# A fused decoder step: retention outer products in four row groups, low-rank products at full height

### What does this kernel compute?

```python
# retention, one token per sample: per head h and sample b
S_new = S * chunk_dec + outer(k_b, v_b)      # 128 x 128, also an output
o     = q_b @ S_new * ...
# RWKV-7 low-rank terms: LORA_DECAY = LORA_A = 64, LORA_G = 160
w_log = -softplus(-(rwkv_w0 + tanh(w_lo) @ rwkv_w2)) - 0.5     # rank 64
a     = sigmoid(rwkv_a0 + a_lo @ rwkv_a2)                      # rank 64
g     = sigmoid(g_lo) @ rwkv_g2                                # rank 160
```

### What was edited?

The decay, a-gate and second g tile of weights and the moving `lgb` become full 128-row tiles, padded with zeros, and the decay and a-gate products use all rows. The decay product and its tanh go directly behind the key section, ahead of the back half's transposes. For the samples, keys and values are written a second time into padded tiles with two columns in each group of 32, so that a transpose puts samples 2j and 2j+1 on partitions 32j and 32j+1; the block-diagonal values become 128 x 2 x 128, and four 2-row matmuls of 256 columns, in four row groups and four PSUM banks, make the outer products. VectorE updates the state in four operations instead of two.

```diff
@@ mixer, buffers
-        lgb = buf("lgb", [LORA_G - P, T])
+        lgb = buf("lgb", [P, T])
+        krx, vrx = buf("krx", [P, B // 2, 32]), buf("vrx", [P, B // 2, 32])
-        ks8 = buf("ks8", [B, 2, P])
-        vdiag = buf("vdiag", [B, B, P])
+        ks8 = buf("ks8", [P, 2, P])
+        vdiag = buf("vdiag", [P, 2, P])
+        PAIRS = B // 2
+        def by_pairs(t):
+            return t[:, TP:T].rearrange("p (j b) -> p j b", b=2)
@@ pe_pass
                 project(pe, i, U_RK, 1)
+                done(pe, "stage_lora", i)
+                bank_free(pe, i, U_W)
+                mm(pe, pj[1][:, 0:T], wst["w"][:], lwa[:], True, True).then_inc(sem("projected"), 1)
...
             if front:
-                done(pe, "stage_lora", i)
-                bank_free(pe, i, U_W)
-                mm(pe, pj[1][:, 0:T], wst["w"][0:LORA, :], lwa[0:LORA, :], True, True).then_inc(sem("projected"), 1)
                 bank_free(pe, i, U_A)
-                mm(pe, pj[0][:, 0:T], wst["w"][LORA:P, :], lwa[LORA:P, :], True, True).then_inc(sem("projected"), 1)
+                mm(pe, pj[0][:, 0:T], wst["a"][:], lwa[:], True, True).then_inc(sem("projected"), 1)
...
-                nc.tensor.transpose(M[0][0:B, 0:P], kr[:, TP:T], ident[:])
-                nc.tensor.transpose(M[0][0:B, P:2 * P], vr[:, TP:T], ident[:]).then_inc(sem("kv8_mm"), 1)
+                nc.tensor.transpose(M[0][:, 0:P], krx[:].rearrange("p j r -> p (j r)"), ident[:])
+                nc.tensor.transpose(M[0][:, P:2 * P], vrx[:].rearrange("p j r -> p (j r)"), ident[:]).then_inc(sem("kv8_mm"), 1)
...
-                vflat = vdiag[:].rearrange("b c d -> b (c d)")
-                mm(pe, M[0][:, :], ks8[:, 0, :], vflat[:, 0:512], True, True)
-                mm(pe, M[3][:, :], ks8[:, 0, :], vflat[:, 512:1024], True, True).then_inc(sem("kv_mm"), 1)
+                for j in range(PAIRS):
+                    two = slice(j * 32, j * 32 + 2)
+                    last = mm(pe, M[j][:, 0:2 * P], ks8[two, 0, :], vdiag[two].rearrange("r b d -> r (b d)"), True, True)
+                last.then_inc(sem("kv_mm"), 1)
@@ act_pass
-                A.copy(wst["w"][:], lowa[:, ci])
+                A.copy(wst["w"][0:LORA], lowa[0:LORA, ci])
+                A.copy(wst["a"][LORA:P], lowa[LORA:P, ci])
...
                 shifted(1, "k", U_RK)
+                projected(act, i, U_W)
+                A.activation(thw[:], pj[1][:, 0:T], ACT.Tanh, scale=0.5, bias=pt[:, PX["w0h"]:PX["w0h"] + 1]).then_inc(sem("w_tanh"), 1)
...
-                projected(act, i, U_W)
-                A.activation(thw[:], pj[1][:, 0:T], ACT.Tanh, scale=0.5, bias=pt[:, PX["w0h"]:PX["w0h"] + 1]).then_inc(sem("w_tanh"), 1)
...
+                A.copy(vrx[:, :, 0:2], by_pairs(pj[0]))
                 A.copy(vr[:], pj[0][:, 0:T]).then_inc(sem("v_copy"), 1)
...
-                A.copy(ks8[:], M[0][0:B, 0:2 * P].rearrange("p (n c) -> p n c", n=2)).then_inc(sem("ks8_ready"), 1)
+                A.copy(ks8[:], M[0][:, 0:2 * P].rearrange("p (n c) -> p n c", n=2)).then_inc(sem("ks8_ready"), 1)
@@ dve_pass
+                if nm == "k":
+                    V.tensor_tensor(krx[:, :, 0:2], by_pairs(ta), by_pairs(tb), add)
...
-                V.tensor_tensor(vdiag[:], ks8[:, 1:2, :].broadcast_to([B, B, P]), diag8[:], mult).then_inc(sem("vdiag_ready"), 1)
+                V.tensor_tensor(vdiag[:], ks8[:, 1:2, :].broadcast_to([P, 2, P]), pair[:].unsqueeze(2).broadcast_to([P, 2, P]), mult).then_inc(sem("vdiag_ready"), 1)
...
-                for half, bank in enumerate((M[0], M[3])):
-                    bs = slice(4 * half, 4 * half + 4)
-                    last = V.scalar_tensor_tensor(out=snew[:, bs, :], in0=sin_[:, bs, :], scalar=dcol[:, 2:3], in1=v4(bank), op0=mult, op1=add)
+                for j in range(PAIRS):
+                    bs = slice(2 * j, 2 * j + 2)
+                    last = V.scalar_tensor_tensor(out=snew[:, bs, :], in0=sin_[:, bs, :], scalar=dcol[:, 2:3],
+                                                  in1=M[j][:, 0:2 * P].rearrange("p (b v) -> p b v", b=2), op0=mult, op1=add)
                 last.then_inc(sem("snew_ready"), 1)
@@ start of the mixer's passes, GpSimd and ScalarE
+                nc.gpsimd.memset(krx[:], 0.0)
+                nc.gpsimd.memset(vrx[:], 0.0)
+                for n in ("w", "a", "gb"):
+                    nc.gpsimd.memset(wst[n][:], 0.0)
...
+                act.wait_ge(sem("mshift_zero"), 1)
```

More of the change, by code:

```diff
@@ L111, in constants @@
     out["slot"] = np.tile(np.arange(P)[None, :], (P, 1)).astype(np.float64)
[L112 to L115, removed]
+    pair = np.zeros((P, 2))
+    for b in range(2):
+        pair[b::2, b] = 1
+    out["pair"] = pair
     return {k: np.ascontiguousarray(v.astype(np.float32)) for k, v in out.items()}
@@ L250, in mixer_phase @@
         scanm = buf("scanm", [P, T])
-        diag8 = buf("diag8", [B, B, P])
+        pair = buf("pair", [P, 2])
         lwa = buf("lwa", [P, T])
         lga = buf("lga", [P, T])
-        lgb = buf("lgb", [LORA_G - P, T])
+        lgb = buf("lgb", [P, T])
         mulora = buf("mulora", [P, 6])
@@ L334, in _ @@
                 for n, t in (("rope", rope), ("retdec", retdec), ("retcol", retcol[:]), ("mk", mk[:]), ("mlo", mlo[:]),
-                             ("scanm", scanm[:]), ("diag8", diag8[:])):
+                             ("scanm", scanm[:]), ("pair", pair[:])):
                     act.dma_start(t, k[n]).then_inc(sem("const_in"), 16)
@@ L350, in _ @@
                 act.activation(lga[:], lga[:], ACT.Tanh, scale=0.5)
-                act.activation(lgb[:], lgb[:], ACT.Tanh, scale=0.5).then_inc(sem("lora_tanh"), 1)
+                act.activation(lgb[0:LORA_G - P], lgb[0:LORA_G - P], ACT.Tanh, scale=0.5).then_inc(sem("lora_tanh"), 1)
                 act.wait_ge(sem("const_in"), 16 * 14)
@@ L356, in _ @@
                 nc.vector.memset(prow[:], 0.0).then_inc(sem("prow_zero"), 1)
+                nc.vector.memset(lgb[:], 0.0).then_inc(sem("lgb_zero"), 1)
                 nc.vector.memset(stat[:], 1.0).then_inc(sem("stat_zero"), 1)
@@ L387, in _ @@
                 dve.wait_ge(sem("mulora_ready"), 2)
+                dve.wait_ge(sem("lgb_zero"), 1)
                 for n, (m, dst) in enumerate(((P, lwa), (P, lga), (LORA_G - P, lgb))):
@@ L395, in _ @@
                 nc.vector.tensor_scalar(lga[:], lga[:], 0.5, 0.5, mult, add)
-                nc.vector.tensor_scalar(lgb[:], lgb[:], 0.5, 0.5, mult, add).then_inc(sem("lora_ready"), 1)
+                nc.vector.tensor_scalar(lgb[0:LORA_G - P], lgb[0:LORA_G - P], 0.5, 0.5, mult, add).then_inc(sem("lora_ready"), 1)
             @block.tensor
@@ L781, in pe_pass @@
                 mm(pe, M[0][:, 0:T], mean128[:], os_[:], True, True).then_inc(sem("omean_mm"), 1)
-        wst = {"w": buf("wst_w", [P, P]), "ga": buf("wst_ga", [P, P]), "gb": buf("wst_gb", [LORA_G - P, P])}
+        wst = {n: buf("wst_" + n, [P, P]) for n in ("w", "a", "ga", "gb")}
         def act_pass(act, i, n):
@@ L802, in act_pass @@
                 last_pass(act, "g_copy", i)
-                A.copy(wst["w"][:], lowa[:, ci])
+                A.copy(wst["w"][0:LORA], lowa[0:LORA, ci])
+                A.copy(wst["a"][LORA:P], lowa[LORA:P, ci])
                 A.copy(wst["ga"][:], g2a[:, ci])
-                A.copy(wst["gb"][:], g2b[:, ci]).then_inc(sem("stage_lora"), 1)
+                A.copy(wst["gb"][0:LORA_G - P], g2b[:, ci]).then_inc(sem("stage_lora"), 1)
             if front:
```

### Where does the old version spend its time?

The page is one execution under the profiler, slowest core; times in us unless marked ns, Lnnn a source line. Parts: engine busy times, 40 slices in busy tenths (PEclk is TensorE's granted clock), DMA queues, the critical chain, the costliest instruction groups (busy, mean ns, idle before and its releaser), DMA issues. The chain is left out here.

```text
span 880.0 us, 17338 instructions
## 1 busy us (share of the span) xinstructions
PE 763.8 (87%) x6935; PEld 541.7 (62%) x6935; DVE 412.1 (47%) x930; ACT 176.2 (20%) x427; POOL 74.8 (9%) x70
## 2 busy tenths in 40 slices
PE   3699999999999999999999999665589979877974
PEld 1467877777777877778777775323575545434531
DVE  3134454465465464564564657994323313212224
ACT  3131221312403312313213122002101001000003
POOL 0000000000000000000000007980000000000000
PEclk9999999999999999999999999795589989989988
DMA  9933523424225125224233250202899999999993
GB/s 276 260 97 102 142 73 101 119 57 140 74 72 147 52 69 146 74 77 139 72 100 119 52 187 23 74 4 105 363 420 416 420 417 419 417 420 421 417 407 126
DMA packets 110121, 167.55 MB, mean 190 GB/s; under 512 B 7569, under 2 KB 91883, under 8 KB 97916
## 3 DMA queue, kind: packets, MB, share of 16 engines
q1 hardware_dynamic: 106380, 158.96, 51.3%
q0 software_dynamic: 1664, 4.98, 1.5%
q10 hardware_dynamic: 2032, 2.98, 1.1%
HBM read 158.48 MB, written 8.43 MB: 190 GB/s over the span
## 5 line engine op out<-in xcount | busy, mean ns | idle before, releaser
L274 PE MATMUL bank<-room,wall 128*128 128x264 f32 (+1 forms) x1152 | 289.1, 398 | 13.6 <-PEq L139 8.3
L274 PEld LDWEIGHTS bank<-room,wall 128*128 128x128 f32 x1152 | 212.1, 191 | 64.2 <-issue 18.5
L1654 PE MATMUL bank<-ring,xg 128*32 128x256 f32 x1024 | 71.8, 430 | 25.9 <-DMA ring<-in_expert_w_gate_dram 23.6
L1654 PEld LDWEIGHTS bank<-ring,xg 128*32 128x32 f32 x1024 | 39.8, 123 | 59.6 <-issue 39.4
L1626 PE MATMUL bank<-G,xn 128*128 128x128 f32 x384 | 47.0, 284 | 3.0 <-DVE G L1869 3.0
L1626 PEld LDWEIGHTS bank<-G,xn 128*128 128x128 f32 x384 | 45.5, 199 | 3.3 <-issue 3.1
L1690 PE MATMUL bank<-ysb,SW 128*128 128x512 f32 (+1 forms) x84 | 39.9, 610 | 0.0
L274 PE MATMUL bank<-wall,merged 128*128 128x512 f32 (+1 forms) x128 | 36.8, 601 | 2.5 <-DVE merged L1374 2.5
L1162 POOL DMA_DIRECT2D out_rwkv_p_dram<-zout x8 | 4.9, 617 | 371.2 <-ACT zout L869 370.5
L1677 PE MATMUL bank<-ring,hT 128*32 128x512 f32 x256 | 29.3, 595 | 6.2 <-ACT hT L1754 6.2
L1885 DVE TENSOR_TENSOR x<-x,bank 128x512 f32<-128x512 f32 (+1 forms) x42 | 28.7, 684 | 9.4 <-PE bank L1690 9.4
(11 more groups left out here) (369 smaller groups left out, 1185.1 us busy)
## 6 DMA issues: line engine op xcount, KB each, us to landing
wall<-in_w_in_dram SPq DMA_DIRECT2D x72, 512.0 KB, 3.9
ring<-in_expert_w_gate_dram SPq DMA_DIRECT2D x32, 1024.0 KB, 26.7
ring<-in_expert_w_up_dram SPq DMA_DIRECT2D x32, 1024.0 KB, 26.8
ring<-in_expert_w_down_dram SPq DMA_DIRECT2D x28, 1024.0 KB, 26.6
room<-in_state_ret_dram SPq DMA_DIRECT2D x8, 512.0 KB, 4.8
out_ret_s_dram<-room POOLq DMA_DIRECT2D x8, 512.0 KB, 3.4
wall<-in_w_out_dram SPq DMA_DIRECT2D x8, 512.0 KB, 3.5
ring<-in_expert_w_down_dram SPq DMA_DIRECT2D x8, 512.0 KB, 15.2
```

The lines of the kernel that those rows point to most:

```text
L274: return nc.tensor.matmul(out, lhsT, rhs, start=start, stop=stop, skip_group_check=loose)
L1654: last = mm((GB, UB)[m][quad(i), 0:DE], xg[q % 2][:, kk, quad(i)], place(stage * QE + i)[:, kk * DE:(kk + 1) * DE], start=(kk == 0), stop= ...
```

### What were the times without the change?

| | before |
|---|---|
| median of 3 runs | 883.46 us (883.0 to 883.9) |
| the profiled execution | 881.67 us, span 880.0 us |
| TensorE matmul busy | 763.8 us (87%) |
| VectorE busy | 412.1 us (47%) |
| ScalarE busy | 176.2 us (20%) |
| mean granted TensorE clock | 0.942 |

### What was expected?

TensorE was taken to bound the mixer passes. Terms of 0.3 + 1.1 - 0.1 = 1.3 us a pass, 1.4 with fewer height changes, times 8 gave 11 us: 872 us, 8 in 10 between 865 and 880.

### Did it help?

Run time went down by 1.7%.

The changed kernel takes 868.6 us (868.0 to 869.5) against 883.7 us before: ratio 0.9829, 95% interval 0.9812 to 0.9846, so 13.6 to 16.6 us faster. The profiled execution has a span of 867.8 us at a granted TensorE clock of 0.941.

What follows compares the result with a forecast made beforehand.

Steps and rivals of the forecast that it cites:

- changes of tile height: TensorE, mixer pass: fewer of them raise the summed gain from 1.3 to 1.4 us a pass.
- the eight records of the outer products: Outer products on TensorE: 1.9 us one behind the other, 0.5 overlapping four deep; 0.8 taken, a gain of 1.1.
- The weight loads that the forecast feared: Outer products on TensorE: if row groups don't overlap, eight loads lie bare at 0.18 us each a pass.
- the four state updates: VectorE: four operations instead of two, 1.7 us estimated against 1.40, hidden in a 1.88 us half section; at most 0.2 shows.
- the padded copies: Copies into padded tiles, 0.16 us each, said to lie behind TensorE.
- The low-rank products: Decay and a-gate products on TensorE: 1.28 us now, four full-height records cost 1.0; net gain about 0.3 a pass.
- the wait of 0.56 us: Gap within the 1.28 us of decay and a-gate products; the tanh was to run during transposes and prods instead.
- The terms that the forecast did sum: Per mixer pass: 0.3 low-rank products, 1.1 outer products, less 0.1 given back, 1.3 us together.
- The feared other side: Row groups don't overlap and weight loads lie bare: about 11 us slower, 894 us; chance of slower 0.05.

### Why the prediction came out right

The forecast was 872 us (865 to 880), by 11 us of savings; the measured time is 868.6 us, a saving of 15.1 us. Direction, path and main cause held; what was too small is one term, the changes of tile height.

**What the kernel is bound by.** The forecast said that TensorE sets the length of a mixer pass and that the end moves with it. It does: a pass fell from 61.74 to 60.00 us, eight times that is 13.9, and of the 12.2 us that the profiled execution gained all were there at the start of the expert phase (602.43 against 614.70 us).

**The main cause: four row groups side by side.** The forecast took 0.8 us for the eight records of the outer products, doubting that they would overlap four deep; they take 0.64, against 1.91 before. The same kernel with all four matmuls put into one row group takes 1.92 us for them and is 11.5 us slower (1.3% of the time, 9.9 us by its passes); with two groups they take 1.07. That shows the overlap itself to be the cause, and not the smaller matmuls or the spreading over four banks (whether the overlap also needs a bank for each group was not tried). All told the outer products' part gives 1.04 us a pass, 8.3 us: 1.27 on the section, less what the next point lists. The weight loads that the forecast feared are over in 0.31 us with four groups and stretch over 1.59 with one, but even there they cost nothing: eight records of 256 columns with eight loads took 1.92 us in one group, four of 512 with four loads in the kernel before 1.91.

The Trainium skill ("TensorE: Matmul & The Clock Gate", Part 3) says that loads overlap with matmuls in flight only when the row group differs. The trace does not bear out the "only": in one row group the third load starts at 389.99 us, together with the second matmul record, and ends at 390.18, before the third starts at 390.21. The same part of the Trainium skill gives a speedup of 3.07 for four row tiles of 512 columns. Here it is 1.92 / 0.64 = 3.0 for 256 columns of fp32.

**What VectorE gives back.** The forecast had at most 0.2 us a pass for the four state updates; 0.15 is lost around the one-column products, as the updates take 1.66 us instead of 1.40 and these products start 0.05 us behind them. The forecast also said that the padded copies lie behind TensorE and cost nothing. For the copy of the keys that failed: it puts 0.08 us into VectorE's row, and 0.06 shows behind the bonus product, since TensorE waits there for the two operations that follow the copy. Of the eight kernels traced, the four with the copy take 1.71 to 1.72 us from the bonus product to the value section, the four without it 1.65 to 1.66. So at this place the changed kernel is no longer bound by TensorE alone.

**The low-rank products: right size, for a reason only half right.** The forecast said: the two 64-row products overlap now, at full height they cost 1.0 instead of 0.7, but the wait of 0.56 us goes, net 0.3. Measured, 1.28 became 1.00. But moving the decay product alone takes the whole wait away and gains nothing (ratio 1.0004, pass 61.88 against 61.74 us), since each lone 64-row product among 128-row ones costs 0.64 us and not 0.45. And full height at the old place leaves the two at 1.29 us, with the wait. Height and place pay only together.

**The term that was mis-sized: changes of tile height.** The forecast put 0.1 us a pass beside the sum for them, and did not look at the g products at all. Padding the 32-row g tile to 128 rows alone takes 0.30 us off a pass (ratio 0.998, 1.8 us measured, 2.4 by the passes). At each change of height the first weight load starts with its own matmul and not ahead of it, and each record beside the change is about 0.1 us late: in the kernel before, the two records of the 32-row product start at 371.81 and 372.14 and the next record at 372.45, steps of 0.33 and 0.31 us, where full-height records among their like follow every 0.22. The Trainium skill states the rule without a price ("TensorEngine Tiling (Array Packing)", Tiling Modes, Key Properties: changing the tiling mode drains TensorE). The traces agree in that no load runs ahead across a change, and give the price.

The terms that the forecast did sum came out at 0.28 + 1.27 - 0.21 = 1.34 us a pass, where it had 1.3; beside them it allowed 0.1 for the changes of height. These were 0.28 at the g products and 0.11 in the stretch behind the a-gate product, 0.39 together (the 0.11 needed the wait to be gone as well), which with rounding make the measured 1.74. That the summed terms came out so close is in part luck: the row groups gave 0.17 more than forecast, and VectorE took 0.11 more.

**What stays open.** Of the measured 15.1 us the passes explain at most 13.9, the rest is within the interval of 13.6 to 16.6; the profiled executions differ by 12.2 alone. There the first pass gained nothing (its bonus product starts at 70.59 us against 70.49), 13.0 us were gained when the last transposes began (512.78 against 525.75), and 0.7 was lost again before the expert phase, for a reason not followed up. The 15.1 us may be 1 to 2 us high: the kernels with one row group, with two, and with the decay product moved back stand 11.5, 4.7 and 5.4 us from the changed kernel by the ratios but 9.9, 3.2 and 3.2 by eight passes, and the kernel before took 881.2 and 882.2 us in the two later series of runs, not 883.7. The feared other side, bare weight loads and 894 us, did not come near: even in one row group the section was no longer than before the change.

### What carries over to other kernels?

Small products over few rows are cheap only side by side: put each on its own block of 32 partitions (here each also had its own bank), and issue them in a row, so that a fixed cost of about 0.2 us for entering and leaving the tile height is paid once. A single short product between full-height ones is better padded with zeros to 128 rows. When an engine waits for a result in every pass, ask whether taking the wait away also splits up work that overlapped; here the wait of 0.56 us and the overlap it sat behind were worth the same. And when the bound engine gets faster, an operation of 0.08 us on another engine that used to cost nothing can begin to count.

### What did the hardware show that was not expected?

- In the first pass the key section starts at 44.13 us in both kernels and takes 5.5 us before, 6.2 after, though it is the same sixteen records. TensorE had been idle 8.3 and 9.2 us. From 44 to 49 us the granted clock is 0.64 before and 0.50 after, which is the 1.2 GHz level throughout; from 50 to 60 us it is 1.00 in both. This costs the changed kernel's profiled execution 0.7 us. It is not a property of the change: the kernel with one row group, the same up to this place, took 5.7 us for the section at a clock of 0.60. The windows, first of the kernel before, then two of the changed kernel (stretch and length, busy time and count of TensorE, its weight loads, VectorE, ScalarE and GpSimd, granted clock, share and GB/s of the transfers):

```profile
44.00:49.00 5.00, 4.87 (x14) 3.85 (x15) 0.25 (x2) 0.70 (x3) 0.16 (x3) 0.64 0.37 108
...
44.00:49.00 5.00, 4.87 (x11) 3.74 (x12) 0.25 (x2) 1.09 (x4) 0.88 (x8) 0.50 0.39 108
50.00:60.00 10.00, 9.07 (x40) 7.23 (x39) 3.80 (x11) 2.23 (x6) 0.00 (x0) 1.00 0.30 78
```

- A wait and a change of height cost the same behind them: the stretch from the receptance section takes 12.10 us after a wait, 12.09 after a 64-row product without a wait, and 11.99 after neither. That is why taking only the wait away gained nothing there.
